# Unread matrix products taken out of the mixers, and the routing that follows them put in another order

## The edit

In the mixers, the idle products ahead of `turn_cols` (11), of `turn_keys` (4) and of the first attention turn (8) are gone, and 7 ahead of the first `gla_scores` become 3; two convolutions and one sum stand at other places, and each `att_finish` stands one place behind the products that it reads. In the second `joined`, the logits of the first three tiles are made as one product with the router as the stationary side, copied and turned back; `turn_h(2)` stands between the halves of `project(3)`; `keep_x(2)` stands between the two halves of tile 3, and `keep_x` no longer waits for the turn of `h`. In the experts, `route` waits for the ids later, the sum that makes `dense` stands behind `own_rows`, the two halves of the first rows are split one behind the other, `place` stands ahead of the fifth weight chunk, and the first bias load and the turn of the gates stand at other places.

```diff
@@ -418,8 +418,9 @@
     att_step = {first[7] + 1 + (5 * i) // 4: i for i in range(NA + 3)}
+    finish_at = {m + 1: i - 2 for m, i in att_step.items() if 2 <= i <= NA + 1}
     conv_order = (0, 1, 3, 4, 2, 5)
-    conv_at = [first[1] + 3, first[1] + 7, first[3] + 2, first[3] + 6, first[3] + 10, first[3] + 14]
+    conv_at = [first[1] + 3, first[1] + 7, first[3] + 1, first[3] + 8, first[3] + 10, first[3] + 14]
     norms_at = first[7] + 4
@@ -443,7 +444,7 @@
     for q in range(6 * D // 512):
-        due = piece_at[half_pieces[2 * q + 1]] + 7
+        due = piece_at[half_pieces[2 * q + 1]] + (11 if q == 2 else 7)
         at_m = min(m for m in att_step if m >= due) if due > max(ml_step) else next(
@@ -726,7 +727,6 @@
                     pe.wait_ge(rows_ready.sem, 1)
-                    idle(c.banks[:, 6, :], 11)
                     pe.wait_ge(exps_done.sem, 1)
@@ -734,7 +734,6 @@
                 def turn_keys():
-                    idle(c.banks[:, 4, :], 4)
                     pe.wait_ge(scaled.sem, 1)
@@ -744,7 +743,7 @@
                         pe.wait_ge(*taken[0])
-                        idle(c.banks[:, 7, :], 7)
+                        idle(c.banks[:, 7, :], 3)
                     pe.wait_ge(k_copied.sem, 1)
@@ -811,7 +810,7 @@
                         pe.wait_ge(at_copied.sem, i)
-                    idle(c.banks[:, 6, :], {0: 8, 11: 4}.get(i, 0))
+                    idle(c.banks[:, 6, :], {11: 4}.get(i, 0))
                     pe.wait_ge(probs.sem, i + 1)
@@ -1359,8 +1358,8 @@
                 for m in range(stop_at):
-                    if m in att_step and att_step[m] >= 3:
-                        att_finish(att_step[m] - 3)
+                    if m in finish_at:
+                        att_finish(finish_at[m])
                     if m < end:
@@ -1533,6 +1532,8 @@
         junk = spare
+        FIRST = (TT - 1) * P
+        logits_T = None if entering else spare[0:E, 0:FIRST]
 
@@ -1583,8 +1584,8 @@
 
-                def project(t):
-                    for n in range(2):
+                def project(t, halves=(0, 1)):
+                    for n in halves:
                         bank = c.banks[:, 2 * (t % 2) + n, :]
@@ -1632,11 +1633,23 @@
 
-                def logits(t):
+                def first_logits():
                     pe.wait_ge(router_in.sem, 16 * len(after["loads"]))
-                    pe.wait_ge(h_lo.sem, 2 * t + 2)
+                    pe.wait_ge(h_lo.sem, 2 * (TT - 1))
                     for k in range(DT):
-                        nc.tensor.matmul(c.banks[:, 6, t * E:(t + 1) * E], after["hT"][:, k, tile(t)], after["router"][:, k, :],
+                        last = nc.tensor.matmul(c.banks[0:E, 6, 0:FIRST], after["router"][:, k, :], after["hT"][:, k, 0:FIRST],
+                                                start=(k == 0), stop=(k == DT - 1))
+                    last.then_inc(last_ready.sem, 1)
+
+                def turn_logits():
+                    pe.wait_ge(last_taken.sem, 1)
+                    for t in range(TT - 1):
+                        nc.tensor.transpose(c.banks[:, 7, t * E:(t + 1) * E], logits_T[:, tile(t)], c.ident[0:E, 0:E])
+
+                def last_logits():
+                    pe.wait_ge(h_lo.sem, 2 * TT)
+                    for k in range(DT):
+                        nc.tensor.matmul(c.banks[:, 7, (TT - 1) * E:TT * E], after["hT"][:, k, tile(TT - 1)], after["router"][:, k, :],
                                          start=(k == 0), stop=(k == DT - 1))
@@ -1646,9 +1659,9 @@
                 turn_h(1)
-                project(3)
-                turn_h(2)
                 if entering:
+                    project(3)
+                    turn_h(2)
                     latents(0)
@@ -1656,11 +1669,13 @@
                 else:
-                    logits(0)
-                    logits(1)
-                    logits(2)
+                    project(3, (0,))
+                    turn_h(2)
+                    project(3, (1,))
+                    first_logits()
                     turn_h(3)
-                    logits(3)
+                    turn_logits()
+                    last_logits()
 
@@ -1719,6 +1734,9 @@
                     root(t)
+                if not entering:
+                    act.wait_ge(last_ready.sem, 1)
+                    nc.scalar.activation(logits_T, c.banks[0:E, 6, 0:FIRST], ACT.Copy).then_inc(last_taken.sem, 1)
                 if entering:
@@ -1805,7 +1823,9 @@
 
-                    dve.wait_ge(h_turned.sem, 2 * t + 2)
+                    if entering:
+
+                        dve.wait_ge(h_turned.sem, 2 * t + 2)
                     c.dve(dve, centred(wide, t, slice(0, D), gain))
@@ -1821,11 +1841,13 @@
                                 low_w(m)
+                            if not entering:
+                                keep_x(t - 1)
                     variance(t, last)
...
                     make_h(t)
-                    if t >= 1:
+                    if t >= 1 and (entering or t < TT - 1):
                         keep_x(t - 1)
@@ -3496,9 +3518,9 @@
                              no_pairs[:].rearrange("b s o -> b (s o)")).then_inc(no_pairs_in.sem, 16)
+                bias_1(0)
                 for k in range(2, RAW):
                     load_expert_chunk(c, A, sp, 0, k, first_place(k))
-                bias_1(0)
                 for k in range(RAW, 8):
@@ -3704,8 +3726,8 @@
                 count_members()
+                first_rows(0, turned_bank)
                 turn_gates()
-                first_rows(0, turned_bank)
 
@@ -3802,9 +3824,7 @@
 
-                    dve.wait_ge(ids_made.sem, 1)
-                    v.tensor_copy(id_row[:], id_int[:])
-                    c.dve(dve, v.tensor_tensor(logits[:], c.banks[:, 6, 0:TT * E].rearrange("p (t e) -> p t e", t=TT),
+                    c.dve(dve, v.tensor_tensor(logits[:], c.banks[:, 7, 0:TT * E].rearrange("p (t e) -> p t e", t=TT),
                                                spread(rb[:], TT), ALU.add))
@@ -3813,6 +3833,8 @@
                     c.dve(dve, last)
+                    dve.wait_ge(ids_made.sem, 1)
+                    v.tensor_copy(id_row[:], id_int[:])
                     c.dve(dve, v.tensor_copy(top_f[:], top_i[:]))
@@ -3829,12 +3851,16 @@
                                                ALU.mult))
+
+                def gates_by_expert():
+
                     v.tensor_reduce(dense[:], gated_hot.rearrange("p t k e -> p t e k"), AX.X, ALU.add).then_inc(gates_ready.sem, 1)
...
                     dve.wait_ge(ranks.sem, 1)
+                    v.tensor_copy(count[:], c.banks[:, 1, TT * E:(TT + 1) * E])
                     c.dve(dve, v.tensor_copy(rank[:], c.banks[:, 1, 0:TT * E].rearrange("p (t e) -> p t e", t=TT)))
@@ -3844,7 +3870,6 @@
 
-                    c.dve(dve, v.tensor_copy(count[:], c.banks[:, 1, TT * E:(TT + 1) * E]))
                     c.dve(dve, v.tensor_scalar(extra[:, 0, :], count[:], float(CAP), None, ALU.is_gt))
@@ -3898,12 +3923,13 @@
                 own_rows()
-                place()
+                gates_by_expert()
                 low(0, 0, first_place(0))
                 low_first_rows(0, turned_bank, 0)
-                low(1, 1, first_place(1))
                 low_first_rows(0, turned_bank, 1)
-                for k in range(2, 7):
+                for k in range(1, 7):
+                    if k == 4:
+                        place()
                     low(k, k, first_place(k))
@@ -4028,12 +4054,13 @@
                 last.then_inc(exps.sem, 1)
-                act.wait_ge(gates_turned.sem, 1)
-                nc.scalar.activation(gates_T[:], c.banks[:, 7, 0:P], ACT.Copy).then_inc(gates_copied.sem, 1)
                 for k in range(8):
                     high(k, k, landed(k, 0), k >= SPLIT, first_place(k))
-                    if k in (1, 2):
-                        high_first_rows(0, turned_bank, k - 1)
+                    if k == 2:
+                        high_first_rows(0, turned_bank, 0)
+                        high_first_rows(0, turned_bank, 1)
+                        act.wait_ge(gates_turned.sem, 1)
+                        nc.scalar.activation(gates_T[:], c.banks[:, 7, 0:P], ACT.Copy).then_inc(gates_copied.sem, 1)
                 silu(0, 0, False)
...
                 for k in range(3):
```

## The program it belongs to

```python
# first block: rmsnorm, one projection, three mixers side by side, one projection out
z = rmsnorm(x, norm_g) @ w_in
att = band_chunk_attention(aq, ak, av, rel_bias)          # 6 heads, softmax
ml  = mlstm_chunkwise(silu(conv(mq)), silu(conv(mk)), mv, mi + b_i, mf + b_f)
gla = gla_chunkwise(gq, gk, gv, log_sigmoid(ga @ w_alpha + b_alpha) / 16)
x = x + concat(gated att, ml, gla) @ w_out
# second block: attention (MLA) and RWKV-7, one projection out, a layer norm, then experts
logits = h @ router_w + router_b                          # 32 experts
top, idx = top_k(logits, 4); gates = softmax(top)
for e in range(32):                                       # slots of 128 tokens, sorted by expert
    u = clamped_swiglu(h[tokens of e] @ w1[e] + b1[e])
    y[tokens of e] += gate * (u @ w2[e] + b2[e])
out = layer_norm(alpha * h + y) 
```

## Where the time went without the edit

| what | us |
| --- | --- |
| median of 3 runs (lowest to highest) | 1932.54 (1931.31 to 1939.41) |
| the profiled execution, and its span | 1939.87, 1938.0 |
| TensorE busy in the span | 1867.0 (96%) |
| VectorE busy in the span | 1620.9 (84%) |
| TensorE busy from 60 to 120 us, from 120 to 180, from 180 to 242 | 59.39, 58.99, 58.79 |
| from 745 to 765: TensorE busy, granted clock | 17.94, 0.70 |
| from 765 to 792: TensorE busy, granted clock | 19.81, 0.78 |
| from 812 to 850: TensorE busy, granted clock | 37.41, 1.00 |
| `place` on VectorE, first instruction's start to the last one's | 773.88 to 778.37 |
| the first two experts' slots (L3841) on VectorE | 771.82 to 773.96 |

### Profiler output for the unedited kernel

How to read it: one execution, slowest core, us unless ns; L and a number is a source line. 1 busy time by engine, 2 the same in 40 slices (tenths; PEclk the granted TensorE clock), 3 DMA queues, 4 the chain that set the end, 5 groups by cost and what they waited for, 6 DMA issues and landing times.

```text
span 1938.0 us, 27277 instructions
## 1 busy us (share of the span) xinstructions
PE 1867.0 (96%) x9408; PEld 1520.5 (78%) x9408; DVE 1620.9 (84%) x1752; ACT 1144.5 (59%) x1146; POOL 323.8 (17%) x336
## 2 busy tenths in 40 slices
PE   7999999999999998999999999999999999999997
PEld 6877777866777877888888888888888888888884
DVE  6877677944567577899999999999999999999996
ACT  4423344235563322577777777777777777777773
POOL 2101110020362510611111111111111111111110
PEclk9999999999997987999999999999999999999998
DMA  8545544041001233999999999999999999999994
GB/s 232 173 140 187 166 148 177 22 120 55 1 18 39 89 112 146 312 347 397 391 397 398 389 397 393 390 391 387 393 393 386 394 382 391 398 386 394 388 367 151
DMA packets 176817, 525.11 MB, mean 271 GB/s; under 512 B 30754, under 2 KB 48242, under 8 KB 176754
## 3 DMA queue, kind: packets, MB, share of 16 engines
q1 hardware_dynamic: 152722, 457.48, 62.2%
q0 software_dynamic: 21952, 66.78, 11.9%
q10 hardware_dynamic: 2080, 0.01, 0.1%
HBM read 499.08 MB, written 25.15 MB: 270 GB/s over the span
## 4 chain that ended last, share of the span: by engine, by line
PE 59%; DVE 2%; issue 0%; POOLq 0%; POOL 0%; DVEq 0%
PE banks L3614 54%; PE banks L3602 3%; PE banks L3608 1%; PE banks L3682 0%; DVE expert_weights L3962 0%; DVE x_tokens L3958 0%; DVE weights_lo L3753 0%; PE banks L3703 0%; DVE x_tokens L3969 0%; DVE x_tokens L3841 0%; PE banks L3740 0%; PE banks L3673 0%; DVE rows_lo L3783 0%; DVE member L3821 0%; DVE route_work L3863 0%
## 5 line engine op out<-in xcount | busy, mean ns | idle before, releaser
L3753 DVE TENSOR_TENSOR weights_lo<-expert_weights,weights_hi 128x2048 fp32r<-128x2048 f32 x384 | 876.9, 2289 | 65.3 <-ACT weights_hi L4000 62.3
L4000 ACT ACTIVATE weights_hi<-expert_weights 128x2048 fp32r<-128x2048 f32 x384 | 738.7, 1926 | 264.4 <-PE banks L3614 252.2
L3614 PE MATMUL banks<-weights_hi,rows_hi 128*128 128x512 f32 x1024 | 319.2, 393 | 0.0
L3614 PE MATMUL banks<-weights_hi,rows_lo 128*128 128x512 f32 x1024 | 315.5, 389 | 0.0
L3614 PE MATMUL banks<-weights_lo,rows_hi 128*128 128x512 f32 x1024 | 273.8, 389 | 0.0
L3614 PEld LDWEIGHTS banks<-weights_hi,rows_hi 128*128 128x128 f32 x1024 | 189.8, 188 | 44.9 <-issue 7.3
L3614 PEld LDWEIGHTS banks<-weights_hi,rows_lo 128*128 128x128 f32 x1024 | 192.3, 188 | 40.5
L3614 PEld LDWEIGHTS banks<-weights_lo,rows_hi 128*128 128x128 f32 x1024 | 192.3, 188 | 39.9
L3614 PE MATMUL banks<-weights_hi,u_hi 128*128 128x512 f32 x512 | 161.0, 396 | 0.0
L3614 PE MATMUL banks<-weights_hi,u_lo 128*128 128x512 f32 x512 | 157.9, 390 | 0.0
L3614 PE MATMUL banks<-weights_lo,u_hi 128*128 128x512 f32 x512 | 136.9, 389 | 0.0
(11 more groups left out here) (620 smaller groups left out, 2696.6 us busy)
## 6 DMA issues: line engine op xcount, KB each, us to landing
expert_weights<-in_exp_w SPq DMA_DIRECT2D x384, 1024.0 KB, 10.5
enter_rows<-in_ada_w POOLq DMA_DIRECT2D x24, 1024.0 KB, 6.5
w_in_landing<-in_w_in SPq DMA_DIRECT2D x16, 384.0 KB, 3.4
second_landing<-in_w_in SPq DMA_DIRECT2D x12, 512.0 KB, 3.7
x_tokens<-in_x SPq DMA_DIRECT2D x8, 512.0 KB, 7.2
w_in_landing<-in_w_in SPq DMA_DIRECT2D x8, 512.0 KB, 3.6
rwkv_room<-in_w_o SPq DMA_DIRECT2D x8, 512.0 KB, 6.4
w_in_landing<-in_w_in SPq DMA_DIRECT2D x12, 256.0 KB, 5.1
```

Of the source, the lines that this page charges most:

```text
L3614: last = nc.tensor.matmul(c.banks[:, bank + n, :], left[:, 2 * q + kk, :], right[:, q, kk * FF + n * 512:kk * FF + (n + 1) * 512], start=s ...
L3753: nc.vector.tensor_tensor(w_lo[:, ch % SPLIT, :], c.raw[:, ch % RAW if place is None else place, :], w_hi[:, ch % SPLIT, :], ALU.subtract) ...
L4000: nc.scalar.activation(w_hi[:, ch % SPLIT, :], c.raw[:, ch % RAW if place is None else place, :], ACT.Copy).then_inc(hi_ready.sem, 1)
```

## Expected

The prediction took TensorE to set the end almost everywhere. Net gains of 3 us in the mixers, 2 us in the logits and 1 us in the routing summed to 6 us, giving 1926.5 us, range 1919 to 1934.

## Timing with the edit

The edit hardly moved the run time (+0.32%).

The changed kernel is slower. Its median of 20 runs is 1938.59 us (1931.24 to 1946.03), against 1932.45 us (1927.0 to 1939.41) for 20 runs of the kernel before; the ratio is 1.0032, 95% interval 1.0022 to 1.0043. The forecast was 1926.5 us in 1919 to 1934, so both the direction and the range missed.

The account below looks back on a forecast made before the run.

Parts of the forecast that it names:

- `place`: Experts' start: the token-slot work, 4.5 us, now between weight splits where VectorE has little to spare, may make TensorE wait 1 us.
- a gain of half a microsecond: First rows of the experts: splitting both row halves ahead of the second weight chunk takes some 0.5 us off a 1.91 us wait.
- The forecast's case for a slower kernel: Mixers' waits return with a halved clock for a few stretches and `place` stalls the first expert: about 1943 us; slower 0.06.
- The mixers: Mixers: dropping 27 of 42 unread products frees about 6 us; as they fill waits, half is counted, 3 us.
- The feared price, a lower clock: Mixers, in the slower case: the unread products had kept the clock up; 12 us at half clock without them.
- The logits: Second `joined`: one wide product for three tiles should keep the clock up; net gain 2 us.
- The three terms named: Logits: the turn saves 0.9 us, the last logits 1.1 us, and `keep_x(2)` delays tile 3 by about 1 us.
- The loss of 1 us by the later last tile: Logits: `keep_x(2)` delays tile 3 by about 1 us.
- The routing ahead of the first weights: Routing: later ids wait 0.4 us, earlier splits some 0.5, row products up to 1 if clock holds; net 1 with `place`.
- The later wait for the ids: Routing: waiting later for the ids gives about 0.4 us.
- The loop hands on what comes before it: Loop of experts: unchanged and limited by TensorE, it passes the earlier gain of 6 us on to the end.

## Afterwards

### Why the prediction was wrong

**The main cause.** The change is slower because it moves `place`, the 4.4 us of VectorE that compute the token slots, from ahead of the first weight split to between the fourth and the fifth, and one weight split (2.3 us) from ahead of the low part of the first rows' second half to behind it. From there on VectorE must split a 1 MB chunk for every 2.72 us of TensorE's products, and it needs 2.28 us for each split plus the small steps. It had been idle for 2.6 us up to the second expert and gets 6.6 us more to do, so it reaches that expert's rows 3.5 us later after the first weight product than before. TensorE waits 3.48 us for their low part, runs its first chunk in 4.44 instead of 2.86 us at half its clock, and in the profile of the changed kernel then waits 1.19 us for rows that GpSimd fetched late. The first two experts take 60.2 us instead of 54.2. With `place` alone put back they take 54.3, and the time is 1933.67 us, 1.0004 of the kernel before (0.9984 to 1.0025), where the whole change has 1.0032 (1.0022 to 1.0043). With `place` moved alone in the kernel before, where the weight split keeps its old place, the wait for the second expert's rows is 0.6 us as before, though there TensorE also starts the first weights 1.2 us late for a bias load, which helps VectorE; that kernel is 0.73% slower (0.55 to 0.92) for another reason, fetched rows that come 13.0 us late. With the mixers as before, the change with `place` back and without has 1.0009 and 1.0020, intervals that overlap. So the traces show the mechanism, and the size in the changed kernel is 5 us by the one pair of ratios and 2 by the other, each uncertain by some 4. Without this loss the change would be about as fast as the kernel before, and not faster: see what stays open.

**`place` (predicted: TensorE waits 1 us).** This is the step that failed. The slack of VectorE was seen as small, and its cost was put down as 1 us of waiting. It measured 6.0 us in the trace. Three things were left out of the sum. Splitting both halves of the first rows ahead of the second weight chunk was counted as a gain of half a microsecond only; that it puts one weight split more behind `place` was put at nothing. The slack was not measured: it was 2.6 us up to the second expert, and 6.6 us were put into it. And a wait of 3.48 us is paid twice, the second time in the clock: behind it two products take 1.06 us, where they take 0.62 before and after, and the granted clock from 815 to 819.5 us is 0.62. The page "Perfetto Trace Analysis" of the Trainium skill, section Matmul Optimizations, says that the matmul engine scales power with its use and so should get its products back to back; this trace agrees, by the numbers just given. The forecast's case for a slower kernel did name a stall by `place`, at the first expert; it came at the second.

**The mixers (predicted: 3 us of the 6 us of removed products).** Wrong as well, by size: 0.7 us in the trace, and 1.0008 (0.9991 to 1.0025) for this part alone, which is no gain and may be a small loss. From 90 to 105 us VectorE is busy for 14.6 of 15 us in both kernels. TensorE got to the gate columns 2.5 us sooner and then waited 2.27 and 1.91 us for VectorE. The products removed there had filled TensorE's waits for VectorE. That no row before showed a wait behind them meant that they were the wait. The feared price, a lower clock, was small: a granted 0.88 and 0.78 over 10 us, and 1.00 on both sides.

**The logits (predicted: 2 us net).** The three terms named, 0.9 and 1.1 us of gain and 1 us of loss, add up to 1 us and not to 2. The mechanism held, a clock of 1.00 through these products instead of 0.50 to 0.52 from 753 us on, and its size was under-rated: from the last projection's start to the end of the logits 58.4 us instead of 62.6, that is 4.2 us, and the part alone makes the kernel faster, 0.9979 (0.9964 to 0.9993), 4 us. The wide product is itself 2.1 us shorter (5.35 against 7.49), which the sum didn't have; the turn and the last products gave 0.6 and 1.6 us, against 0.9 and 1.1 in the forecast. The loss of 1 us by the later last tile did not show: TensorE turns that tile right behind the wide product, without a wait.

**The routing ahead of the first weights (predicted: 0.9 us by the order of the steps, up to 1 more by the clock).** The clock did not hold: the first rows took 10.03 us, not under 9.34, with a granted 0.50 in their first 5 us. The later wait for the ids gave 0.8 us (the first product of the ranking waits 4.45 us for VectorE instead of 5.22), and the earlier second half saved its half microsecond, with a wait of 1.35 us for 1.91. All in all the first weight product came 4.6 us earlier from the last projection, where the predicted terms come to about 4; but 4.2 of that are the logits, and the routing kept 0.4.

**The loop hands on what comes before it (predicted).** True of the loop: 1046.8 us in both traces. But at its end, in code that the change leaves alone, TensorE has a new wait, 1.7 us in the kernel after. It is in the waits of TensorE from 1890 us on:

```profile
PE banks L3725 <- issue: 1.7, 1, 1.7
PE banks L3762 <- DVE h_mix L4010: 0.9, 1, 0.9
```

**What stays open.** With `place` put back the change wins 4.8 us ahead of the experts and loses nothing in them, and still takes as long as the kernel before (its interval allows a gain of 3 us at most). 1.5 us of that are the new wait at the loop's end. The rest lies, in the one profile, mostly in the second block, code that the change leaves alone: it took 388.6 us in that profile and 386.1 before, and its length differs by up to 11.9 us between profiles, so one profile each does not say whether a change ahead of it makes it longer. The same holds for the whole change: outside the second block the two profiles differ by 2.4 us, where the ratio says 4.3 to 8.3, so about 2 us of the slowdown or more lie outside the pieces that the change touches. The logits alone have 0.9979, and with the routing's reordering but `place` early and the old mixers it is 1.0009: 0.30%, nearly 6 us, uncertain by some 4. Outside the second block the two profiles differ by 3.6 us, of which 3.1 lie in the first two experts, behind a weight chunk that landed 2.26 us late; with the new mixers and the same experts' code there was no such wait. Whether the earlier bias load and the earlier splits make late landings more frequent was not tried by itself, nor was the order of the first rows' splits. The intervals of the ratios are 0.21 to 0.41% wide, as much as what is sought.

### What to carry to other kernels

Work moved behind a starting point costs nothing only while the engine that does it has slack for all that is moved there together; here one of two moves fitted, the other just fitted with 1.2 us lent by another wait, and both together did not. Add them up to each later point at which the fast engine needs that engine, not to the next instruction. A filler without a wait behind it is not free time: look at what the engine that feeds the next real product is doing meanwhile, and if it is busy throughout, removing the filler turns it into a wait. Where a chain of slow transfers hangs on a small result (here 16 scatters and two fetches on the slots), the small result goes first, even if nobody near it waits.

### What the runs showed of the hardware that was not expected

- Unchanged code differs more between executions than most changes here, and TensorE's clock goes with it. The second block took 376.7 to 388.6 us in eight profiles. The granted clock from 600 to 700 us, which lies in it but for the last microseconds of some, was 0.81 in the three longest (386.1 to 388.6 us), 0.83 or 0.88 in the next four (380.0 to 383.2) and 0.95 in the shortest. The causes of a difference are better read from pieces of a trace than from whole spans.
- The wait at the end of the loop is 0 in the kernel before and in the one that moves `place` alone, whose programs for TensorE are the same, and 1.2 to 1.7 us in all six others, whose programs ahead of the loop differ. The instruction that waits and those near it are the same in all. That it depends on where the code lies is a conclusion from these eight profiles; it was not tried by moving code alone. The page "Advanced Engine Details and Errata" of the Trainium skill, section ISA Cache, says that instructions are cached in lines of 256, in 32 KB for an engine and 128 KB for TensorE. A cache of limited size could make such a place matter; no run here shows it.
- Where nothing is late, the expert stretches are steady to 0.1 us: 54.2 us for the first two experts in the three profiles with the old routing and `place` early, 54.3 in one with the new routing, and 1046.8 or 1046.9 us for the loop in seven of eight.
